# A two-block transformer kernel: the gated unit's last steps moved to earlier units, and the two projections swapped

### What is the reference?

```python
def chunked_gmlp(u, v, ln_g, ln_b, w_s, b_s):
    u = jax.nn.gelu(u)
    v = layer_norm_2(jax.nn.gelu(v), ln_g, ln_b)
    vc = v.reshape(B, T // CHUNK, CHUNK, GMLP_GROUPS, GMLP_GROUP_DIM)
    ws = jnp.where(mask[None], w_s, 0.0)
    s = jnp.einsum('gij,bcjge->bcige', ws, vc) + jnp.transpose(b_s)[None, None, :, :, None]
    return u * s.reshape(B, T, GMLP_WIDTH)
...
        proj = h @ w_in[l]
        q, ckv, qi, ki, wi, u, v, ga, gb = jnp.split(proj, splits, axis=-1)
...
        o_lat = sparse_attention(q_lat, q_idx, w_idx, c_kv, ki, rel_bias)
        o_a = jnp.einsum('bthr,rhd->bthd', o_lat, w_uv[l]).reshape(B, T, ATTN_WIDTH)
        y_a = o_a @ w_proj_a[l]
        y_b = chunked_gmlp(u, v, ln_v_g[l], ln_v_b[l], w_spatial[l], b_spatial[l]) @ w_proj_b[l]
        merged = jax.nn.sigmoid(ga) * y_a + jax.nn.sigmoid(gb) * y_b
        x = x + merged @ w_out[l]
```

### What does the change do?

The spatial product moves from the end of unit 15 to the end of unit 10 and writes two other PSUM banks (`TB`, `O_B`). Its output is transposed in two parts at the end of units 11 and 12, through bank `TB`, instead of all at once after unit 17; ScalarE and VectorE make the high and low parts there. The first uses of `O_B` and `TB` by the attention now wait for these readers. Projection b takes units 17 and 18, projection a takes units 19 and 20; the sum of the two gated products is formed as before, at units 19 and 20.

```diff
@@ -77,7 +77,7 @@
 O_Q, O_KV, O_QI, O_KI, O_WI, O_U, O_V, O_GA, O_GB = (int(c) for c in np.cumsum((0, 512, 128, 512, 64, 8, 512, 512, 1024)))
 
 G2 = LAYERS * UNITS
-W_QI, W_K, W_Q, W_V, W_U, W_P1, W_P2, W_OUT, W_R = 0, 2, 3, 5, 8, 17, 19, 21, 25
+W_QI, W_K, W_Q, W_V, W_U, W_PB, W_PA, W_OUT, W_R = 0, 2, 3, 5, 8, 17, 19, 21, 25
 GELU_AT = (W_V, W_V + 1, W_U, W_U + 1)
 GATE_AT = (7, 10, 11, 12, 13, 14, 15, 16)
 TOP_AT = {5: (0, 0), 6: (0, 1), 7: (0, 2), 9: (1, 0), 10: (1, 1), 11: (1, 2)}
@@ -92,10 +92,9 @@
 GATHER_BANKS, FIRST_BANKS = (4, 7, 4, 7), (4, 7, 1, 2)
 FIRST = [(0, 0), (0, 1)] + [x for p in range(PAIRS - 1) for x in ((p + 1, 0), (p, 2), (p + 1, 1))] + [(PAIRS - 1, 2)]
 PLACES = 3
-YB_BANKS = (2, 3)
 PROJ_BANKS = ((5, 6), (7, 4))
 
-X_IX, X_QL, X_LNV, X_SP, X_S = 4, 8, 8, 15, 11
+X_IX, X_QL, X_LNV, X_SP, X_YB, X_S = 4, 8, 8, 10, 11, 11
 
 
 def raw_inc(u):
@@ -290,7 +289,7 @@
         sp_done, sp_out, ybT_done, yb_hi, yb_lo = [sem(x) for x in ("sp_done", "sp_out", "ybT_done", "yb_hi", "yb_lo")]
         s2_done, s2_max, s2_exp, s2_prob, t2_done, t2_c, v2_done, v2_c, a2_done, a2_hi, a2_lo = [sem(x) for x in (
             "s2_done", "s2_max", "s2_exp", "s2_prob", "t2_done", "t2_c", "v2_done", "v2_c", "a2_done", "a2_hi", "a2_lo")]
-        proj_1, proj_2, pm_hi, pm_lo = [sem(x) for x in ("proj_1", "proj_2", "pm_hi", "pm_lo")]
+        proj_b, proj_a, pm_hi, pm_lo = [sem(x) for x in ("proj_b", "proj_a", "pm_hi", "pm_lo")]
         rt_copied, rt_mm, rt_scaled, rt_in, rt_exp, comb_ready = [sem(x) for x in (
             "rt_copied", "rt_mm", "rt_scaled", "rt_in", "rt_exp", "comb_ready")]
         RT_BACK, RT_POS = 1, 2
@@ -375,7 +374,7 @@
             if u in (U_WO + 3, UNITS - 1):
                 return U_WO - 1
             if u == G2 + W_OUT + 3:
-                return G2 + W_P2 + 1
+                return G2 + W_PB + 1
             if u == G2 + W_R:
                 return u - 3
             return u - 3 if u in (U_FF, U_FF + 1, UNITS, UNITS + 1) else u - 2
@@ -460,7 +459,7 @@
                 if s >= 1:
                     pe.wait_ge(v2_c, s)
                 else:
-                    pe.wait_ge(ql_c, 4)
+                    pe.wait_ge(sp_out, TT)
                 for i in range(2):
                     for b in range(a + 1):
                         last = nc.tensor.matmul(ps[:, O_B, i * P:(i + 1) * P], ckv[:, b, :], pT[:, (2 * i + b) * P:(2 * i + b + 1) * P], start=b == 0, stop=b == a)
@@ -470,7 +469,7 @@
                 if s >= 1:
                     pe.wait_ge(a2_lo, s)
                 else:
-                    pe.wait_ge(ql_c, 4)
+                    pe.wait_ge(yb_lo, 2)
                 for i in range(2):
                     last = nc.tensor.matmul(ps[i * HD:(i + 1) * HD, TB, 0:P], w_uv[:, (2 * p + i) * HD:(2 * p + i + 1) * HD], o_lat[:, i, :], start=True, stop=True)
                 last.then_inc(a2_done, 1)
@@ -582,9 +581,9 @@
             col_of = {W_Q + j: O_Q + 256 * j for j in range(2)}
             col_of.update({w: o for w, o in zip(GELU_AT, (O_V, O_V + 256, O_U, O_U + 256))})
             col_of.update({w: O_GA + 256 * g for g, w in enumerate(GATE_AT)})
-            for w in range(W_Q, W_P1):
+            for w in range(W_Q, W_PB):
                 load2(w, w2[:, :, col_of[w]:col_of[w] + 256], KC, 256)
-            for w0, name in ((W_P1, "w_proj_a_2"), (W_P2, "w_proj_b_2")):
+            for w0, name in ((W_PB, "w_proj_b_2"), (W_PA, "w_proj_a_2")):
                 for j in range(2):
                     load2(w0 + j, t[name].rearrange("o (k p) n -> p (o k) n", p=P)[:, :, 512 * j:512 * (j + 1)], CC, 512)
             e_in = [t[n].rearrange("o e (p k) n -> p (o e) (k n)", p=P) for n in ("w_gate_2", "w_up_2", "w_down_2")]
@@ -603,7 +602,7 @@
             for k in range(4):
                 load2(W_OUT + k, t["w_out_2"].rearrange("o (k p) n -> p (o k) n", p=P)[:, 2 * k:2 * k + 2, :], 2, D)
             sp.wait_ge(ybT_done, 2)
-            sp.wait_ge(proj_2, 2)
+            sp.wait_ge(proj_a, 2)
             load_duo(2)
             load2(W_R, t["router_group_w_2"].rearrange("o (k p) n -> p (o k) n", p=P), KC, 36, 0, 4)
             load2(W_R, t["router_expert_w_2"].rearrange("o (k p) n -> p (o k) n", p=P), KC, 36, 4, 32)
@@ -971,11 +970,11 @@
                         last = nc.scalar.activation(E2[:, s % 4, i, 0:nk], E2[:, s % 4, i, 0:nk], ACT.Exp, bias=nm2[:, s % 4, i:i + 1], accum_out=rs2[:, s % 4, i:i + 1])
                     last.then_inc(s2_exp, 1)
 
-            for w in range(W_P1):
+            for w in range(W_PB):
                 small(w, 0)
                 exponentials(w, 0)
                 small(w, 1)
-                if w < W_P1 - 1:
+                if w < W_PB - 1:
                     hi2(G2 + w + 2, W_COLS.get(w + 2, UCOLS))
                 exponentials(w, 1)
                 if w == X_LNV + 1:
@@ -1018,16 +1017,16 @@
                     act.wait_ge(lateT_done, KV_T)
                     nc.scalar.activation(ckvT, ps[:, TB, 0:T], ACT.Copy)
                     nc.scalar.activation(kiT, ps[:, TB, T:2 * T], ACT.Copy).then_inc(lateT_c, 1)
-            hi2(G2 + W_P1 + 1)
-            for w in range(W_P1, W_OUT):
+                if w in (X_YB, X_YB + 1):
+                    r = w - X_YB
+                    act.wait_ge(ybT_done, r + 1)
+                    nc.scalar.activation(br_hi[:, 1, 2 * r:2 * r + 2, :], ps[:, TB, :].rearrange("p (c t) -> p c t", c=2), ACT.Copy).then_inc(yb_hi, 1)
+            hi2(G2 + W_PB + 1)
+            for w in range(W_PB, W_OUT):
                 hi2(G2 + w + 2, W_COLS.get(w + 2, UCOLS))
-                if w == W_P1:
-                    for r in range(2):
-                        act.wait_ge(ybT_done, r + 1)
-                        nc.scalar.activation(br_hi[:, 1, 2 * r:2 * r + 2, :], ps[:, YB_BANKS[r], :].rearrange("p (c t) -> p c t", c=2), ACT.Copy).then_inc(yb_hi, 1)
-                if w >= W_P2:
-                    j = w - W_P2
-                    act.wait_ge(proj_2, j + 1)
+                if w >= W_PA:
+                    j = w - W_PA
+                    act.wait_ge(proj_a, j + 1)
                     nc.scalar.activation(xT_hi[:, 4 * j:4 * j + 4, :], gT[:, 4 * j:4 * j + 4, :], ACT.Copy, scale=0.5).then_inc(pm_hi, 1)
             for w in range(W_OUT, W_OUT + 3):
                 if w + 2 == W_R:
@@ -1526,32 +1525,33 @@
                 if w == X_SP:
                     for a in range(TT):
                         dve.wait_ge(sp_done, a + 1)
-                        last = nc.vector.tensor_tensor(vg[:, a, :], ps[:, a, :], lnv_g, ALU.mult)
+                        last = nc.vector.tensor_tensor(vg[:, a, :], ps[:, (TB, O_B)[a], :], lnv_g, ALU.mult)
                     then(last)
                     for a in range(TT):
                         last = nc.vector.tensor_tensor(vg[:, a, :], vg[:, a, :], lnv_b, ALU.add)
                     then(last)
                     for a in range(TT):
                         nc.vector.tensor_tensor(ug[:, a, :], ug[:, a, :], vg[:, a, :], ALU.mult).then_inc(sp_out, 1)
-            for w in range(W_P1, W_OUT):
+                if w in (X_YB, X_YB + 1):
+                    r = w - X_YB
+                    dve.wait_ge(yb_hi, r + 1)
+                    nc.vector.tensor_tensor(br_lo[:, 1, 2 * r:2 * r + 2, :], ps[:, TB, :].rearrange("p (c t) -> p c t", c=2),
+                                            br_hi[:, 1, 2 * r:2 * r + 2, :].bitcast(F32), ALU.subtract).then_inc(yb_lo, 1)
+            for w in range(W_PB, W_OUT):
                 dve.wait_ge(unit_done, G2 + w + 1 + SPLIT_CREDIT)
-                j = (w - W_P1) % 2
-                c0 = 4 * j + (0 if w < W_P2 else 8)
+                j = (w - W_PB) % 2
+                c0 = 4 * j + (8 if w < W_PA else 0)
                 for r in range(2):
                     g = gT[:, c0 + 2 * r:c0 + 2 * r + 2, :]
                     y = ps[:, PROJ_BANKS[j][r], :].rearrange("p (c t) -> p c t", c=2)
                     last = nc.vector.scalar_tensor_tensor(out=g, in0=g, scalar=1.0, in1=y, op0=ALU.add, op1=ALU.mult)
-                last.then_inc(proj_1 if w < W_P2 else bank_d, 1)
-                if w < W_P2:
+                last.then_inc(proj_b if w < W_PA else bank_d, 1)
+                if w < W_PA:
                     split2(G2 + w + 2)
-                    for r in range(2 if w == W_P1 else 0):
-                        dve.wait_ge(yb_hi, r + 1)
-                        nc.vector.tensor_tensor(br_lo[:, 1, 2 * r:2 * r + 2, :], ps[:, YB_BANKS[r], :].rearrange("p (c t) -> p c t", c=2),
-                                                br_hi[:, 1, 2 * r:2 * r + 2, :].bitcast(F32), ALU.subtract).then_inc(yb_lo, 1)
                 else:
                     dve.wait_ge(bank_d, j + 1)
                     m, other = gT[:, 4 * j:4 * j + 4, :], gT[:, 8 + 4 * j:8 + 4 * j + 4, :]
-                    nc.vector.tensor_tensor(m, m, other, ALU.add).then_inc(proj_2, 1)
+                    nc.vector.tensor_tensor(m, m, other, ALU.add).then_inc(proj_a, 1)
```

(38 more changed lines are left out.)

### What does the profiler show before the change?

How to read it: one execution, slowest core, us unless ns; L and a number is a source line. 1 busy time by engine, 2 the same in 40 slices (tenths; PEclk the granted TensorE clock), 3 DMA queues, 4 the chain that set the end, 5 groups by cost and what they waited for, 6 DMA issues and landing times.

```text
span 1361.9 us, 21687 instructions
## 1 busy us (share of the span) xinstructions
PE 1288.4 (95%) x8713; PEld 1091.6 (80%) x8713; DVE 907.2 (67%) x1467; ACT 585.4 (43%) x911; POOL 52.5 (4%) x82
## 2 busy tenths in 40 slices
PE   7999999999999899999998999969989979999996
PEld 6999999878888799989987888859889966555553
DVE  3999877875555779997686655575786772223223
ACT  3345675444444434566644444444545442111111
POOL 1000000000000000000000000011013000011000
PEclk8999999989999899999998999989999989999999
DMA  9764434465555456443465555555445676999994
GB/s 288 245 195 150 156 98 155 155 216 185 185 185 189 150 185 203 152 149 111 122 212 172 189 192 187 186 180 169 142 140 194 226 282 269 421 422 420 420 421 191
DMA packets 172583, 289.70 MB, mean 213 GB/s; under 512 B 10388, under 2 KB 143140, under 8 KB 160204
## 3 DMA queue, kind: packets, MB, share of 16 engines
q1 hardware_dynamic: 169580, 281.55, 59.1%
q0 software_dynamic: 2752, 6.82, 1.9%
q10 hardware_dynamic: 160, 0.08, 0.0%
HBM read 287.36 MB, written 3.16 MB: 213 GB/s over the span
## 4 chain that ended last, share of the span: by engine, by line
PE 63%; DVE 25%; ACT 5%; issue 3%; DMA 3%; SPq 1%; DVEq 0%; ACTq 0%
PE ps L1800 10%; PE ps L1802 10%; PE ps L1801 10%; DVE w_lo L1154 8%; PE ps L1851 8%; PE ps L2297 7%; DVE cvh L1277 5%; PE ps L1853 4%; ACT w_hi L735 3%; PE ps L2329 3%; DMA raw<-in_w_up 2%; PE ps L2340 2%; DVE nm L1234 1%; DVE gT L1194 1%; DVE x_nat L1200 1%
## 5 line engine op out<-in xcount | busy, mean ns | idle before, releaser
L1154 DVE TENSOR_TENSOR w_lo<-raw,w_hi 128x2048 fp32r<-128x2048 f32 (+1 forms) x165 | 367.0, 2224 | 144.1 <-ACT w_hi L735 143.9
L735 ACT ACTIVATE w_hi<-raw 128x2048 fp32r<-128x2048 f32 (+1 forms) x165 | 307.4, 1863 | 228.9 <-PE ps L1802 214.2
L1800 PE MATMUL ps<-xT_both,w_lo 128*128 128x256 f32 x680 | 197.6, 291 | 0.1
L1801 PE MATMUL ps<-xT_both,w_hi 128*128 128x256 f32 x680 | 192.9, 284 | 0.0
L1802 PE MATMUL ps<-xT_both,w_hi 128*128 128x256 f32 x680 | 192.9, 284 | 0.0
L1851 PE MATMUL ps<-xT_both,w_hi 128*128 128x512 f32 x496 | 175.8, 399 | 0.0
L1800 PE MATMUL ps<-w_hi,xT_both 128*128 128x256 f32 (+2 forms) x536 | 162.0, 302 | 1.9 <-DVE w_lo L1154 1.6
L1801 PE MATMUL ps<-w_lo,xT_both 128*128 128x256 f32 (+2 forms) x536 | 159.2, 297 | 0.0
L1802 PE MATMUL ps<-w_hi,xT_both 128*128 128x256 f32 (+2 forms) x536 | 159.1, 297 | 0.0
L1800 PEld LDWEIGHTS ps<-xT_both,w_lo 128*128 128x128 f32 x680 | 130.8, 192 | 3.1 <-issue 2.5
L1801 PEld LDWEIGHTS ps<-xT_both,w_hi 128*128 128x128 f32 x680 | 131.0, 193 | 0.2
(11 more groups left out here) (412 smaller groups left out, 2258.5 us busy)
## 6 DMA issues: line engine op xcount, KB each, us to landing
raw<-in_w_in SPq DMA_DIRECT2D x72, 1024.0 KB, 5.1
raw<-in_w_ff SPq DMA_DIRECT2D x64, 1024.0 KB, 5.3
raw<-in_w_down SPq DMA_DIRECT2D x10, 1024.0 KB, 15.5
raw<-in_w_up SPq DMA_DIRECT2D x10, 1024.0 KB, 17.0
w_exp<-in_w_down SPq DMA_DIRECT2D x10, 1024.0 KB, 17.1
raw<-in_w_o SPq DMA_DIRECT2D x8, 1024.0 KB, 4.9
w_exp<-in_w_gate SPq DMA_DIRECT2D x8, 1024.0 KB, 16.4
raw<-in_w_gate SPq DMA_DIRECT2D x8, 1024.0 KB, 17.2
```

Source lines behind the costliest of these rows:

```text
L735: nc.scalar.activation(split_of(u)[0][:, 0:n], raw[:, u % RAW, 0:n], ACT.Copy).then_inc(hi_done, 1)
L1154: nc.vector.tensor_tensor(split_of(u)[1][:, 0:n], raw[:, u % RAW, 0:n], split_of(u)[0][:, 0:n].bitcast(F32), ALU.subtract).then_inc(split_ ...
L1800: nc.tensor.matmul(out_, left[1], right[0], start=start, stop=False)
L1801: nc.tensor.matmul(out_, left[0], right[1], start=False, stop=False)
```

### What were the times without the change?

| | |
|---|---|
| time, median of 3 runs (lowest, highest) | 1363.08 us (1361.93, 1363.75) |
| profiled execution, its own time | 1363.75 us |
| its span in the profile | 1361.9 us |
| mean granted TensorE clock | 0.979 |
| TensorE matmul busy | 1288.4 us, 95% |
| VectorE busy | 907.2 us, 67% |
| ScalarE busy | 585.4 us, 43% |
| chain that ended last | TensorE 63%, VectorE 25%, ScalarE 5% |

### What did the forecast say?

TensorE sets the pace except from about 995 to 1021 us, where VectorE does. Step 2 4.7 us late, less 2.6 us leaving the late part, is +2.1, plus 0.5 for the clock: 1365.7 us, between 1363.2 and 1368.4.

### Faster or slower?

Run time went up by 0.58%.

The changed kernel takes 1371.32 us (median of 4 runs, 1369.94 to 1372.79) against 1363.41 us before in the same runs: 7.9 us more, a ratio of 1.0058 with a 95% interval of 1.0042 to 1.0075. The prediction was 1365.7 us, from 1363.2 to 1368.4.

What follows compares the result with a forecast made beforehand.

Steps and rivals of the forecast that it cites:

- the new banks cost nothing by themselves: Second block's attention and spatial product: the new banks, like the swap of the two projections, add no time by themselves.
- the first low part: VectorE's queue at units 10 and 11: one low-part subtraction, 0.64 us, enters ahead of step 2's probabilities; TensorE waits for it.
- a return of the lower level: After a longer TensorE wait, 256-column matmuls may again take 0.41 us, not some 0.28; up to 1.3 us, 0.5 taken.
- VectorE carry the chain: From about 995 to 1021 us waits run on VectorE; after 1020.7 us TensorE is close to fully busy.
- the moved passes (3.9 us): Three VectorE passes enter units 10 and 11 ahead of step 2's probabilities; with a low part, these come about 4.5 us later.
- the delay at 4.7 us: TensorE's step 2 starts at about 1025.4 us, 4.7 us late, after the second wait, transposes and half a unit.
- The two waits that it foresaw: TensorE waits at unit 11's end for the three passes, at unit 12's for the first low part, until near 1022 us.
- The net of +2.1 us: Stage total before the clock allowance: step 2 4.7 us late, less 2.6 us of work leaving the late, TensorE-bound part.
- The way that was foreseen to a time no slower: Part of VectorE's 4.5 us falls into gaps before the exponentials, and the 0.9 us first-projection wait closes: about 1363.9 us.
- Swapping the projections: Late stage: the swap of the two projections costs nothing by itself.

### Why was the prediction wrong?

**The main cause of the measured outcome.** The attention of the second block goes in eight steps, and TensorE takes one piece of each of several steps in every half of a unit. The output product of step 0 in unit 13 now shares PSUM bank `TB` with the second turned part of the gated product, and waits until VectorE has made the low part of it. The low part stands at the end of unit 12 in VectorE's queue, behind 2.29 us of weight splitting and 1.29 us of probabilities. TensorE stood 4.21 us there, and then ran at the lower clock for a while, which cost another 1.56 us: together 5.8 of the 8.2 us that the stage lost in the traces. Two runs show it. With the high and the low part of that second turned part made earlier in unit 12, and nothing else changed, the kernel took 1366.21 us in place of 1371.32. With a wait of 4.11 us put at the same place of the kernel before, and nothing moved, it took 1369.84 us in place of 1363.67.

**The step that failed.** The prediction let TensorE go on after the transposes of step 2, which stand just ahead of that output product, as it had before the change, and said that "the new banks cost nothing by themselves". The diff has the line that says otherwise: the first output product waits for both low parts (`pe.wait_ge(yb_lo, 2)`), where it waited for a copy long done. The prediction placed the first low part in VectorE's queue and followed it, but left out the second, and so found no wait behind it. The missing term is 4.2 us, and 1.1 us more of the lower clock came with it than the prediction had allowed. The Trainium skill's page "Perfetto Trace Analysis", section "Optimizing Tensor Performance", says that independent matmul groups should rotate through different PSUM banks, so that reading out one overlaps the next group's matmuls; here two independent groups were put into one bank, and the 4.21 us wait agrees with it.

**The clock.** The prediction took 0.5 us for a return of the lower level, 1.3 us at most. It cost 1.56 us, and behind the missed wait. Behind the long wait of 5.12 us at the end of unit 11 the lower level came too (granted clock 0.50 from 1010 to 1012 us, 0.67 from 1012 to 1014 us), but there it cost nothing, as TensorE next waited 1.75 us for VectorE anyway. The granted clock was 0.60 and 0.55 in the two windows after the missed wait and 1.00 in the same stretch before. With that wait filled by matmuls that count for nothing it stayed at 1.00, and the stretch from the output product of step 0 to the first projection took 35.27 us in place of 36.83. In the timed runs this gain was 1.1 us (1370.19 us), with intervals that overlap, so its size rests on the traces. The Trainium skill, in "TensorE: Matmul & The Clock Gate", Part 1, gives the clock gate two settings, for 2.4 and 1.2 GHz, and none between. The trace agrees: nearly all matmuls of 256 columns in these windows last 0.41 or 0.28 us, so 0.60 and 0.55 are mixtures of the two.

**What held.** The prediction had VectorE carry the chain from about 995 us to the transposes of step 2, had the moved passes (3.9 us) and a low part delay them one for one, and put the delay at 4.7 us. Measured from the same mark it was 5.1 us: from the scores of step 0 to those transposes 20.64 us before, and 23.93 us after, with the 1.80 us of the spatial product ahead of the mark. The two waits that it foresaw for TensorE, at the ends of units 11 and 12, were there with 5.12 and 1.75 us; the second ended at 1021.2 us (foreseen 1022), and they cost nothing beyond this delay, since VectorE set the pace up to step 2. The net of +2.1 us that the prediction gave, without the allowance for the clock, is near what the kernel shows without the bank's wait: with those parts made early it took 2.5 us more than before. The way that was foreseen to a time no slower did not open: the wait ahead of the first projection stayed at 0.91 us. Swapping the projections cost nothing that the traces show: from the first projection to the first product of `w_out` the traces show 24.35 us before and 23.48 us after, and the difference of 0.87 us is what the eight transposes that left had taken.

**The sum with the missed term.** 5.1 us for step 2, 4.2 us for the bank, 1.6 us for the clock, less 1.8 and 0.9 us of work that left the late stage, is 8.2 us. All of these are from the two traces; the timed medians differ by 7.9 us.

**What stays open.** With the spatial product and its three passes alone moved to unit 10 the kernel took 0.8 us more than before (interval -0.8 to +1.8), while its one trace, of the slowest of its ten executions, shows +2.1 us in this stage. How much of the remaining 2.5 us belongs to these passes and how much to the low parts and transposes was not separated further.

### What carries over to other kernels?

When a buffer gets a new tenant, follow its last reader, not its first: find where that reader stands in its engine's queue, and add up everything ahead of it. A short subtraction of 0.68 us at the end of a queue held a bank for 4.2 us, and moving it a few instructions forward made the kernel 5.1 us faster without touching any work. In the traces, work moved into a stretch where its engine sets the pace cost its full duration there (three passes of 3.9 us delayed TensorE by 3.9 us) and gave back only what it had cost where it was (1.8 us), so the two must be summed before the move; the timed runs of that move alone put the net lower (+0.8 us, not +2.1).

### What did the runs show of the hardware?

Waits of nearly the same length were followed by different clocks. In the trace before, the wait of 2.67 us was followed by matmuls at the lower level (granted clock 0.66 from 1010 to 1014 us). In the trace of the kernel before with one wait more in unit 13 the same wait took 2.68 us, and the granted clock from 1010 to 1020 us was 1.00; there the clock was low only from about 1022 us on, in and after the wait of 4.11 us. The next wait for VectorE shows what the lower level had taken: it was 1.61 us in the first trace and 2.78 us in the second, so 1.2 us of lower clock were hidden in it. So the length of one wait did not tell whether the lower level followed; a wait of this order must be given a cost for the clock with a range, here 0 to 1.6 us.
